# Gate logits as one bf16 product of stacked parts, with units, halo state and stage ends reordered

**Trace summary.** One profiled execution on the slowest core, in us unless ns is written; L12 is line 12 of the kernel. 1 busy time (PEld: TensorE's weight loads), 2 busy tenths in 40 slices (PEclk: granted clock), 3 DMA queues, 4 the chain that ended last, 5 costly groups with the idle time before them and its releaser, 6 DMA issues.

```text
span 1255.3 us, 24755 instructions; the slowest of 8 cores (1250.2 to 1255.3 us)
## 1 busy us (share of the span) xinstructions
PE 1167.3 (93%) x7347; PEld 608.1 (48%) x7488; DVE 724.0 (58%) x1436; ACT 603.0 (48%) x1387; POOL 78.6 (6%) x121
## 2 busy tenths in 40 slices
PE   3787998999889999999999999979999999999897
PEld 1333444445456666655555555534444444445443
DVE  3778436666876666666666666743333333346665
ACT  3666437677645555556555555533321212135522
POOL 1000000100010000000000000030003111000011
PEclk9888999999999999999999999999999999999999
DMA  8664102420033100022201543190026855014133
GB/s 209 150 153 122 47 23 54 74 47 26 28 60 64 27 14 15 10 48 52 48 19 39 119 103 86 45 98 1 13 88 73 93 71 63 1 51 134 52 130 122
DMA packets 73520, 83.83 MB, mean 67 GB/s; under 512 B 34320, under 2 KB 59152, under 8 KB 73392
## 3 DMA queue, kind: packets, MB, share of 16 engines
q0 software_dynamic: 53472, 42.51, 21.6%
q1 hardware_dynamic: 19920, 39.73, 10.1%
HBM read 95.30 MB, written 16.84 MB: 89 GB/s over the span
## 4 chain that ended last, share of the span: by engine, by line
PE 78%; DVE 8%; issue 6%; ACT 6%; DMA 1%; DVEq 1%; ACTq 0%; SPq 0%; POOL 0%; POOLq 0%
PE bank L465 24%; PE bank L920 9%; PE bank L879 7%; PE bank L915 4%; PE bank L962 4%; PE bank L934 4%; PE bank L726 3%; PE bank L704 2%; PE bank L516 2%; PE bank L913 2%; PE bank L483 2%; PE bank L510 2%; PE bank L635 2%; PE bank L645 1%; PE bank L509 1%
## 5 line engine op out<-in xcount | busy, mean ns | idle before, releaser
L465 PE MATMUL bank<-wbuf,hTo 128*128 128x512 bf16 x1107 | 260.0, 379 | 5.7 <-DVE kqn L1349 2.6
L465 PEld LDWEIGHTS bank<-wbuf,hTo 128*128 128x128 bf16 x1152 | 129.3, 119 | 96.9 <-issue 3.0
L1056 ACT ACTIVATE PT<-bank 128x512 bf16<-128x512 f32 x192 | 104.2, 595 | 42.7 <-PE bank L518 42.4
L920 PE MATMUL bank<-hTo,wfc 128*128 128x512 bf16 x497 | 117.9, 379 | 0.8
L1335 DVE TENSOR_REDUCE ssq<-sqs 128x8 f32<-128x512 f32 x117 | 79.9, 683 | 60.7 <-ACT sqs L1045 54.7
L1219 ACT ACTIVATE sg<-bank 128x512 f32<-128x512 f32 x64 | 38.2, 597 | 152.0 <-PE bank L920 152.0
L879 PE MATMUL bank<-hTo,wbuf 128*128 128x512 bf16 x374 | 82.5, 379 | 1.8 <-DVE uaT L1415 0.9
L465 PE MATMUL bank<-wbuf,hTh 128*128 128x512 bf16 x323 | 81.0, 392 | 0.9 <-issue 0.2
L920 PEld LDWEIGHTS bank<-hTo,wfc 128*128 128x128 bf16 x512 | 50.1, 98 | 60.4
L1348 DVE TENSOR_TENSOR tr<-bank,rs 128x128 f32<-128x128 f32 x117 | 34.1, 292 | 70.4 <-ACT rs L1005 61.2
L1645 DVE TENSOR_TENSOR sg<-bank,sg 128x512 f32<-128x512 f32 x32 | 22.1, 692 | 85.0 <-ACT sg L1219 85.0
(11 more groups left out here) (214 smaller groups left out, 2083.4 us busy)
## 6 DMA issues: line engine op xcount, KB each, us to landing
wbuf<-w_in POOLq DMA_DIRECT2D x26, 512.0 KB, 5.7
xt<-xs SPq DMA_DIRECT2D x18, 512.0 KB, 4.5
xr<-xs SPq DMA_DIRECT2D x16, 512.0 KB, 3.5
out<-of POOLq DMA_DIRECT2D x16, 512.0 KB, 2.9
scr<-ost SPq DMA_DIRECT2D x32, 130.0 KB, 1.7
nat<-scr SPq DMA_DIRECT2D x32, 130.0 KB, 2.6
scru<-ubst POOLq DMA_DIRECT2D x16, 256.0 KB, 2.3
hTh<-scru SPq DMA_DIRECT2D x16, 256.0 KB, 3.4
```

What stands on the lines that cost most here:

```text
L465: mm = pe.matmul(m.banks[tile % 3], lhsT=m.hsrc(b.L0, 128, b.d, c), rhs=W[:, c, :], start=(c == 0), stop=(c == 7))
L920: mm = pe.matmul(B[2 * p + 1], lhsT=wt[:, goff + c, :], rhs=m.hTo[:, c, tok], start=(c == 0), stop=(c == 7))
L1056: act.activation(out=m.PT[e % 4], in_=m.banks[4 + which], func=AF.Exp, scale=0.125).then_inc(s["ex"], 1)
```

**Timings so far.**

| what | value |
|---|---|
| time, median of 3 runs | 1258.16 us (1258.1 to 1259.01) |
| time of the profiled execution | 1256.85 us |
| its span on the slowest core | 1255.3 us |
| TensorE busy | 1167.3 us, 93% of the span |
| VectorE busy | 724.0 us, 58% |
| ScalarE busy | 603.0 us, 48% |
| first x tile normalised from | 12.58 us (VectorE had waited for the gain, `ngb`) |
| first key product from | 30.03 us (TensorE had waited for the key weights) |
| output projection from | 1114.1 us, after 2.6 us of waiting for VectorE's `yT` |

**Reference program.**

```python
# cut from the reference: the parts that the change acts on
h = _rmsnorm(x, norm_g[i])
qa, ka, va, za, qg, kg, vg, glr, zg, gate_a, gate_b = jnp.split(h @ w_in[i], split_idx, axis=-1)
logit = glr @ w_g2 + b_g                       # glr: 16 columns, w_g2: 16 x 512
lg = jax.nn.log_sigmoid(logit) / 16            # per token and key column
# linear attention, per chunk and head
cum = jnp.cumsum(lg, axis=2)
new_state = exp(last)[..., None] * state + einsum(k * exp(last - cum), v)
o = att(q * exp(cum), k * exp(-cum)) @ v + (q * exp(cum)) @ state
# then dilated attention, the gated merge, the output projection and the per-layer embedding:
y = sigmoid(gA) * yA + sigmoid(gB) * yB
x = x + y @ w_out[i]
x = x + (p[i] @ w_ple[i]) * sigmoid(_rmsnorm(x, g_ple) @ w_ple_gate[i])
```

**Patch.** The fp32 product for the logits, [gate rows of 16 and a bias row] x [32 x 512], becomes one bf16 product over 128 rows. Each fp32 operand is split into a high, a middle and a low bf16 part, and six pairs of parts are stacked along the contraction. The gate rows come out of their projection eight times over, because its weights are repeated eight times; ScalarE copies them as bf16, and VectorE makes the rests by three operations for each group of four units. The weights' parts are made once at the start. The bias goes into ScalarE's exponential. In units 0 to 15 keys and decays come ahead of the next unit's logits and sums. All x tiles are done by the end of the halo state, instead of four of them in steps 0 to 3 of the linear attention. Its last steps, and the waits at the start of the output projection, are changed too.

```diff
-
-def x_slot(t):
-    return t % 4 if t < 28 else t % 2
-
-
-X_BEFORE = [max([p for p in range(t) if x_slot(p) == x_slot(t)], default=None) for t in range(32)]
+    return 6 + t % 2 if t < 26 else 2
 
 
...
+        self.w2_d = din("w2rep", [128, 512], F32)
+        self.parts_d = din("parts", [128, 3], F32)
+        self.gb_d = din("gbT", [128, 4], F32)
         self.w_in = din("w_in", [D, 10256], F32)
...
+        self.w2s = self.alloc("w2s", [128, 512], BF16)
         self.ktk4 = self.ring("ktk", 2, [128, 4, 4, 128], BF16)
         self.Wgl = self.alloc("Wgl", [128, 8, 16], BF16)
+        self.Wglr = self.alloc("Wglr", [128, 8, 128], BF16)
         self.ngb = self.alloc("ngb", [128, D], F32)
         qt = self.alloc("qtT", [128, 8, 4, 128], BF16)
...
         h = u % 4
-        pe.wait_ge(s["glr"], u // 4 + 1)
...
-        pe.matmul(m.banks[0], lhsT=m.w2aug[:, h * 128:(h + 1) * 128], rhs=m.glr, start=True, stop=True).then_inc(
+        pe.matmul(m.banks[0], lhsT=m.w2s[:, h * 128:(h + 1) * 128], rhs=m.glr, start=True, stop=True).then_inc(
             s["lgt_ps"], 1)
 
...
@@ -790,20 +785,20 @@
 
     for t in X_STEPS[0]:
         x_transposes(t)
-    pe.wait_ge(s["wgl_in"], 16)
+    pe.wait_ge(s["wglr"], 1)
     gate_rows(0, m.banks[4])
-    pe.wait_ge(s["g_zero"], 3)
-    pe.wait_ge(s["w2_in"], 16)
+    k_proj(0)
+    pe.wait_ge(s["w2part"], 7)
     logits(0)
-    k_proj(0)
     for u in range(16):
+        if u >= 1:
+            k_proj(u)
         logits(u + 1)
         if u % 4 == 2:
             if u >= 6:
-                pe.wait_ge(s["glr"], u // 4 + 1)
+                pe.wait_ge(s["glrd"], u // 4 + 1)
             gate_rows(u // 4 + 1, m.banks[4])
         if u >= 1:
-            k_proj(u)
             k_transposes(u - 1)
         for t in X_STEPS[1 + u]:
             x_transposes(t)
...
-        q_proj(u)
+        if x >= 1:
+            q_proj(u)
         halo_state(2 * x)
...
         if j < 12:
             logits(u)
             k_proj(u)
-        if j < 15:
-            state_sum(j)
-        for t in X_STEPS[21 + j] if j < 4 else ():
-            pe.wait_ge(s["ktk"], 20 + j)
-            x_transposes(t)
-        if j == 13:
+        if j == 12:
             pe.wait_ge(s["w1_in"], 96)
             pe.wait_ge(s["qtT"], 16)
             pe.wait_ge(s["ef"], 32)
@@ -856,6 +848,8 @@
         if j == 14:
             pe.wait_ge(s["ktT"], 32)
             attn_project(nc, m, s, ALLB[0], ALLB[0].vt, 1024, "v_mm")
+        if j < 15:
+            state_sum(j)
...
 def pe_final(nc, m, s):
     pe = nc.tensor
-    pe.wait_ge(s["yT"], 32)
     pe.wait_ge(s["big_in"], 176)
+    pe.wait_ge(s["y2"], 31)
+    pe.wait_ge(s["sg"], 62)
 
     def out_proj(J):
+        if J % 4 == 0:
+            pe.wait_ge(s["yT"], 29 + J // 4)
...
-        act.activation(out=m.glr[0:16, :], in_=bank[0:16, :], func=AF.Copy).then_inc(s["glr"], 1)
+        act.activation(out=m.glr, in_=bank, func=AF.Copy).then_inc(s["glr"], 1)
...
-        act.activation(out=ef, in_=m.banks[0], func=AF.Exp, scale=-1.0).then_inc(s["ef"], 1)
+        if u == 0:
+            act.wait_ge(s["negb"], 1)
+        act.activation(out=ef, in_=m.banks[0], func=AF.Exp, scale=-1.0, bias=m.negb[:, u % 4:u % 4 + 1]).then_inc(s["ef"], 1)
...
     for u in range(16):
+        decays(u)
         gate(u + 1)
         if u % 4 == 2:
             gate_rows(u // 4 + 1, m.banks[4])
-        decays(u)
         for t in X_STEPS[2 + u]:
             stats(t)
...
         values(j)
+        if j == 14:
+            sines()
...
+    def weight_parts():
+
+        high = m.ek[0].bitcast(BF16)[:, 0:512]
+        mid = m.ek[1].bitcast(BF16)[:, 0:512]
+        v.wait_ge(s["w2_in"], 48)
+        v.tensor_scalar(out=m.negb, in0=m.gbT, scalar1=-1.0, scalar2=None, op0=ALU.mult).then_inc(s["negb"], 1)
+        v.tensor_copy(out=high, in_=m.w2rep).then_inc(s["w2part"], 1)
+        v.wait_ge(s["w2part"], 1)
+        v.tensor_tensor(out=m.ef[0], in0=m.w2rep, in1=high, op=ALU.subtract).then_inc(s["w2part"], 1)
+        v.wait_ge(s["w2part"], 2)
+        v.tensor_copy(out=mid, in_=m.ef[0]).then_inc(s["w2part"], 1)
+        v.wait_ge(s["w2part"], 3)
+        v.tensor_tensor(out=m.ef[1], in0=m.ef[0], in1=mid, op=ALU.subtract).then_inc(s["w2part"], 1)
+        v.tensor_scalar(out=m.w2s, in0=high, scalar1=m.parts[:, 0:1], scalar2=None, op0=ALU.mult).then_inc(s["w2part"], 1)
+        v.wait_ge(s["w2part"], 5)
+        v.scalar_tensor_tensor(out=m.w2s, in0=mid, scalar=m.parts[:, 1:2], in1=m.w2s, op0=ALU.mult, op1=ALU.add).then_inc(
+            s["w2part"], 1)
+        v.wait_ge(s["w2part"], 6)
+        v.scalar_tensor_tensor(out=m.w2s, in0=m.ef[1], scalar=m.parts[:, 2:3], in1=m.w2s, op0=ALU.mult, op1=ALU.add).then_inc(
+            s["w2part"], 1)
+
+    def gate_parts(g, bank):
+
+
+        rest = m.w2rep
+        if g == 0:
+            v.wait_ge(s["w2part"], 7)
+        v.wait_ge(s["glr"], g + 1)
+        v.tensor_tensor(out=rest[64:128, :], in0=bank[64:128, :], in1=m.glr[64:128, :], op=ALU.subtract).then_inc(
+            s["glrd"], 1)
+        v.wait_ge(s["glrd"], g + 1)
+        v.tensor_copy(out=m.glr[64:128, :], in_=rest[64:128, :]).then_inc(s["glrb"], 1)
+        v.wait_ge(s["glrb"], g + 1)
+        v.tensor_tensor(out=m.glr[96:128, :], in0=rest[96:128, :], in1=m.glr[96:128, :], op=ALU.subtract).then_inc(
+            s["glrc"], 1)
 
     def normalise(t):
         v.wait_ge(s["x_rs"], t + 1)
-        v.scalar_tensor_tensor(out=m.xn_of(t), in0=m.xt[x_slot(t)], scalar=m.ss1[:, t:t + 1], in1=m.ngb, op0=ALU.mult,
+        v.scalar_tensor_tensor(out=m.xn_of(t), in0=m.xt[t % 4], scalar=m.ss1[:, t:t + 1], in1=m.ngb, op0=ALU.mult,
                                op1=ALU.mult).then_inc(s["xn"], 1)
 
...
@@ -1544,13 +1579,16 @@
     rows(1)
     rows(2)
     rows(3)
-    v.wait_ge(s["g_zero"], 4)
+    v.wait_ge(s["g_zero"], 3)
+    gate_parts(0, m.banks[4])
     sums(0)
     normalise(4)
     normalise(5)
     for u in range(16):
+        keys(u)
         sums(u + 1)
-        keys(u)
+        if u % 4 == 2:
+            gate_parts(u // 4 + 1, m.banks[4])
         if u >= 1:
             key_rows(u - 1)
...
     for j in range(16):
         u = 20 + j
+        if j < 12 and j % 4 == 0:
+            gate_parts(5 + j // 4, m.banks[1])
         if j >= 2:
             out_rows(j - 2)
+        if 1 <= j < 13:
+            key_rows(u - 1)
         if j >= 1:
             out_norm(j - 1)
-        if 1 <= j < 13:
-            key_rows(u - 1)
         band(j)
         if j < 12:
             sums(u)
             keys(u)
         if j < 15:
             states(j)
-        for t in X_STEPS[21 + j] if j < 4 else ():
-            rows(t)
         if j < 12:
             queries(u)
-        for t in X_STEPS[22 + j] if j < 4 else ():
-            normalise(t)
         if j == 15:
             dve_turns(nc, m, s, 0, 1)
         if j == 12:
...
-    w2aug[16] = gla_gate_b[0]
+    w2rep = np.zeros((128, 512), np.float32)
+    parts = np.zeros((128, 3), np.float32)
+    for row, part in ((0, 0), (16, 1), (32, 2), (64, 0), (80, 1), (96, 0)):
+        w2rep[row:row + 16] = gla_gate_w2[0]
+        parts[row:row + 16, part] = 1.0
```

More of the change, by code:

```diff
@@ L108 @@
 X_ORDER = [j for b in (3, 2, 1, 0) for j in range(4 * b, 4 * b + 4)] + list(range(16, 32))
-X_STEPS = ([[0, 1, 2, 3]] + [[4, 5], [6, 7]] + [[t] for t in range(8, 22)] + [[22, 23], [24, 25], [26, 27], []]
-           + [[28], [29], [30], [31], []])
-def x_slot(t):
-    return t % 4 if t < 28 else t % 2
-X_BEFORE = [max([p for p in range(t) if x_slot(p) == x_slot(t)], default=None) for t in range(32)]
-X_USES = [sum(1 for p in range(t) if x_slot(p) == x_slot(t)) for t in range(32)]
+X_STEPS = ([[0, 1, 2, 3]] + [[4, 5], [6, 7]] + [[t] for t in range(8, 18)] + [[18, 19], [20, 21], [22, 23], [24, 25]]
+           + [[26, 27], [28, 29], [30, 31], [], []])
 def x_bank(t):
-    return 6 + t % 2 if t < 22 else 2
+    return 6 + t % 2 if t < 26 else 2
 class Memory:
@@ L151, in dram @@
         self.gn_d = din("gnb", [128, 256], F32)
-        self.w2_d = din("w2aug", [32, 512], F32)
+        self.w2_d = din("w2rep", [128, 512], F32)
+        self.parts_d = din("parts", [128, 3], F32)
+        self.gb_d = din("gbT", [128, 4], F32)
         self.w_in = din("w_in", [D, 10256], F32)
@@ L186, in sbuf @@
         self.gnb = self.alloc("gnb", [128, 256], F32)
-        self.w2aug = self.alloc("w2aug", [32, 512], F32)
+        self.w2rep = self.alloc("w2rep", [128, 512], F32)
+        self.parts = self.alloc("parts", [128, 3], F32)
+        self.gbT = self.alloc("gbT", [128, 4], F32)
+        self.negb = self.alloc("negb", [128, 4], F32)
         self.gqk = self.alloc("gqk", [128, 2], F32)
@@ L238, in sbuf_gla @@
         self.xt = self.ring("xt", 2, [128, D], F32)
+        self.rmask = self.alloc("rmask", [128, 512], BF16)
         assert self.top <= base
@@ L242, in sbuf_gla @@
         self.ek = self.ring("ek", 2, [128, 512], F32)
-        self.glr = self.alloc("glr", [32, 512], F32)
```

(81 more changed lines are left out.)

**Outcome.** New time over old: 0.9937, so faster.

| | before | after |
|---|---|---|
| time, median | 1258.19 us (1258.10 to 1259.01, 4 runs) | 1250.79 us (1248.89 to 1251.49, 4 runs) |
| ratio, 95% interval | | 0.9937 (0.992 to 0.9955) |
| span, slowest core of the profiled execution | 1255.3 us | 1249.8 us |
| TensorE busy | 1167.3 us | 1151.6 us |
| VectorE busy | 724.0 us | 742.1 us |

A forecast was written before the change was run, and what follows sets the result against it. It took the engine chain, with no engine full, to bound the halo units, and full TensorE the halo state and linear attention. 12 - 3 + 3 - 2 + 2 + 2 = 14 us gained gave 1244 us, range 1231 to 1257.

The forecast's parts named there:

- 0.89 us less of TensorE for each of 32 units: Logits product in all 32 units: fp32 at 1.13 us each becomes bf16 at 0.24, so 0.89 us falls away per unit.
- TensorE is full from the halo state on, so 12 us of 14 are gained there: 16 units from the halo state on: TensorE is full, so 14 us freed lies nearly all on the path; 12 counted.
- 3 us lost in the halo units: Halo's 16 units: VectorE becomes the limit, with rests of about 2 us per group and four more x tiles; 3 lost.
- VectorE makes TensorE idle and its clock stays down: Halo units, way to a slower kernel: loaded VectorE idles TensorE, clock stays lower longer; about 1266 us, slower chance 0.13.
- 3 us gained in the first steps by moving four tiles: Linear attention's first steps: the four x tiles moved to units 12 to 15 no longer disturb them; 3 us gained.
- 2 us lost at the start: Start: more loads before x and VectorE splitting weights first cost 2 us, partly returned by earlier key weights.
- 2 us gained at the linear attention's end: Linear attention's end: most of the 2.35 us wait for ScalarE goes, 2 us gained.
- 2 of 2.6 us gained ahead of the output projection: Output projection: 2 of its 2.6 us of waiting for yT are saved.

**Why the forecast had the direction and twice the size.**

**Main cause.** Making the gate rows' lower parts on VectorE takes back most of what the rest of the change gains. With those three operations per group left out the changed kernel took 1231.62 us, 26.6 less than the 1258.19 before; with them 1250.79, which is 19.2 us back, and 7.4 remain. Their own busy time is 1.8 us for each of 8 groups, 14 us. The forecast had neither size: it priced the rests in the halo units alone, with four tiles, at 3 us, and it counted no gain there from the cheap product and the new order. The two errors have opposite signs. That the time still came out in the forecast's direction and inside its range is luck in part.

**"0.89 us less of TensorE for each of 32 units."** Near. From an fp32 product to the next one's start it was 1.05 us, and from the bf16 one 0.22, so 0.83 us each. (The Trainium skill, "FP8 and Floating Point Precision", "TensorE Precision Notes", counts four passes through the array for fp32. The trace shows two matmul records of a product that together take 1.12 us; it doesn't show passes.)

**"TensorE is full from the halo state on, so 12 us of 14 are gained there."** This is the step that failed. It was read from TensorE's busy time before the change, and it left out what the rests cost in the linear attention. With TensorE's time put back by issuing the new product five times, the kernel took 1260.78 us. The median core took 8.9 us more, 7.7 of them from the halo state on: that was the freed time's worth there, and not 12. In the kernel before, with the product alone made cheap, only 4.4 us of the whole came out. The rests then took it back. Four steps without x tiles (steps 4 to 7) took 44.4 us before, 43.5 with the product alone made cheap, 47.0 in the changed kernel and 42.9 in it without the rests. In the steps with new gate rows VectorE waits up to 3.44 us for ScalarE's copy at the head of its step, and TensorE 2.73 us for VectorE; these steps grew from 12.2 to 14.8 us. Without the rests the 16 steps took 7.2 us less. Most other steps fell only from 10.6 to 10.9 us to 10.3 to 10.4, with the rests or without. That the next ring through the engines holds them there is read from the trace of a run in which ScalarE's squares were left out and these steps stayed at 10.3 us, and is not shown.

**"3 us lost in the halo units."** The stage lost 2.1 us, of which 1.7 is a q product moved into it. The size is near, for other reasons than those given. Its parts are large and opposite: the rests cost 10.4 us there and the four tiles moved forward 4.9. Against them stood about 15 us of gain (an estimate: 10.4 + 4.9, less the 0.4 that the stage lost beside the q product), which the forecast had put at nothing. The cheap product alone gave 2.4 of it.

**"VectorE makes TensorE idle and its clock stays down", the road to a slower kernel.** The mechanism is there and part of the loss, in some cores. On the slowest core the granted clock of 64 to 96 us fell from 0.89 to 0.84; after waits of 1.26 and 1.75 us a key product took 3.62 us instead of 1.89, and groups took 21.5 us. Another core of the same execution, at full clock there, took 19.1. From 32 to 124 us the clock was 0.89 to 0.91 over the cores before, 0.86 to 0.91 after, and 0.93 to 0.94 without the rests. It didn't reach all units. (By the Trainium skill, "TensorE: Matmul & The Clock Gate", "What's actually happening", the clock is set by how busy the array has recently been. The trace agrees in that the half clock came behind the two waits; the busy share of a whole stretch doesn't order the clocks: 27.09 of 32 us had 0.89 before, and 23.48 had 0.98 without the rests.)

**"3 us gained in the first steps by moving four tiles."** Mis-sized on both sides: with the tiles put back the steps took 6.6 us more and the halo units 4.9 less, and the time was 1250.30 us, the same. All of the 6.2 us that the 16 steps gained is this move: with the tiles put back they took 167.9 us, against 167.5 before.

**"2 us lost at the start."** It was 4.8 us to the first gate rows in this execution's median core, and 2.1 to 3.7 in executions of four other kernels with the same start. On the slowest core VectorE waits 9.61 us for the gate weights ahead of the first tile. With loads and preparation behind the first tiles the kernel took 1247.47 us, 3.3 less.

**"2 us gained at the linear attention's end."** Nothing: TensorE's wait of 2.35 us for ScalarE went, but waits of 2.95 us for VectorE's mask and 2.65 us for its copy stand near its place. The way from the last scores to the dilated attention's first grew from 23.5 to 25.9 us. The last steps carry the rotary tables on VectorE as before.

**"2 of 2.6 us gained ahead of the output projection."** Right: from the first merge product to the first output projection 196.2 us before and 193.4 after, 2.8 us. It doesn't show in the way from the last scores to the output projection (761.7 and 762.1 us), where the 2.4 us above and 1.1 us in the products between attention and merge went the other way.

**What stays open.** How the gain beyond the product alone divides among the order of the halo units, the moved waits and the rest of the new order was not tried, nor was the swap of the key copy and the scaling. Why the same start took 22.7 to 27.6 us on the cores of one execution isn't known beyond the wait for the gate weights.

**What to carry to other kernels.**

Before you count freed time on a full engine as gained, look for what sets the pace next: here 0.83 us freed in each step shortened the ordinary ones by 0.3 to 0.5 us. Work that replaces TensorE time and lands on an engine in the chain costs its duration and the waits around it, 19 us for 14 us of work. Look at stretches that only one part of the change touches: the 16 steps gained 6.2 us, yet steps 4 to 7 lost 2.6, and that told the moved tiles from the product. Preparation and helpers belong behind the work that others wait for, at the point where their inputs are surely there: at the start alone that was worth 3.3 us.

**What the runs showed of the hardware.**

Less work on TensorE can come with a lower granted clock. From 32 to 124 us the changed kernel was granted 0.86 to 0.91 over its cores; with its logits product issued five times, and nothing else changed, 0.96 in every core.

The busy share of a stretch doesn't tell the clock. In the halo units TensorE of the changed kernel's slowest core was busy for 23.56 of 32 us at a granted clock of 0.84. With the rests left out it was busy for 23.48 of 32 us, with more matmuls in them (171 records against 137), at 0.98 (core 3 of both):

```profile
64.00:96.00 32.00, 23.48 (x171) 12.75 (x169) 29.94 (x44) 26.49 (x55) 2.22 (x3) 0.98 0.76 182
```

The busy share was the same, and so was the time that TensorE waited (8.5 us). What differed is how it was cut: eight waits of 1.7 us at most here, five of up to 2.8 us there. Core 2 of the changed kernel fits this: the same program, busy for 21.63 us, waits of 1.8 us at most, clock 1.00. Which comes first isn't shown, since a half clock delays TensorE and so shifts the waits too; the length of the waits was not tried by itself.
